# First scan of a two-block layer: gram products of 128 columns, read matrices evacuated by ScalarE and GpSimd, one turn of the values per pair of rounds

## The edit

1. In odd rounds the values are not turned again: vN is now kept per pair of rounds (`vN[pair_of(n) % 2]`), turns_of(n) leaves out j=0, and turn_no counts seven turns per pair.
2. The grams g=0 and g=1 are now halves of one product of beta with alpha and rho together (128 columns: 64 of alpha, 64 of rho), chunks 0 to 3 in g=0 and 4 to 7 in g=1; g=3 and g=4 are the same with kappa. g=2 stays alpha.beta with 64 columns. Each of the four wide grams has 8 products of 128 columns.
3. DVE takes only the alpha half out of each wide gram: for g=0 and g=1 two predicated copies of 256 columns each (tri and invT0), for g=3 and g=4 one mask multiplication of 256 columns (ka). g=2 is one predicated copy of 512 columns. That makes 7 evacuations per round.
4. ACT copies the rho half of each wide gram unmasked into m_rb or m_rk (4 copies of 256 columns, after the turns' copies and ahead of xs).
5. POOL multiplies m_rb and m_rk by their mask in place (mask_reads, two operations of 128x512), after `reads` of the same round and ahead of the bonus operations and of `rates` for the next round.
6. The waits follow: the PE's first gram waits for rho; ACT reads g=0 and g=1 after DVE has read them; DVE reads g=3 and g=4 after ACT has; xs waits for all seven evacuations; the outputs wait for the masked read matrices.

```
 def gram(n, g):      # VectorE
     dve.wait_ge(grams, 5 * n + g + 1)
+    if g == 2:
+        dve.copy_predicated(units(inv0[n % 2]), pick_of(n, 2), units(bank[GRAM_BANK[g]][:, :])).then_inc(gram_out, 1)
+        return
+    lo = g % 3
+    out = bank[GRAM_BANK[g]][:, :].rearrange("p (c w t) -> p c w t", w=2, t=RC)[:, :, 0, :]
+    if g < 2:
+        for to, which in ((tri, 0), (invT0, 1)):
+            dve.copy_predicated(quarter(to[n % 2], lo), tiled(picks[:, rev_of(n) * 3 + which, :], 4), out).then_inc(gram_out, 1)
     else:
-        to = (ka, m_rb[n % 2], m_rk[n % 2])[g - 2]
-        dve.tensor_tensor(units(to), out, tiled(mask_of(n, 0 if g == 2 else 1), 2 * TT), ALU.mult).then_inc(gram_out, 1)
+        dve.wait_ge(read_out, READ_EVACS * n + g)
+        dve.tensor_tensor(quarter(ka, lo), out, tiled(mask_of(n, 0), 4), ALU.mult).then_inc(gram_out, 1)
...
+def mask_reads(n):   # GpSimd
+    for i, of in enumerate((m_rb, m_rk)):
+        pool.wait_ge(read_out, READ_EVACS * n + 2 * i + 2)
+        pool.tensor_tensor(units(of[n % 2]), units(of[n % 2]), tiled(mask_of(n, 1), 2 * TT), ALU.mult).then_inc(masked, 1)
...
 for n in range(1, ROUNDS):
     rates(n)
     reads(n)
+    mask_reads(n)
...
+for g, of in ((0, m_rb), (1, m_rb), (3, m_rk), (4, m_rk)):      # ScalarE
+    act.wait_ge(grams, 5 * n + g + 1)
+    if g < 2:
+        act.wait_ge(gram_out, EYES + GRAM_EVACS * n + 2 * g + 2)
+    of_reads = bank[GRAM_BANK[g]][:, :].rearrange("p (c w t) -> p c w t", w=2, t=RC)[:, :, 1, :]
+    act.activation(quarter(of[n % 2], g % 3), of_reads, ACT.Copy).then_inc(read_out, 1)
...
 def gram(n, g):      # TensorE
-    lhs, rhs = ((beta, alpha), (alpha, beta), (kappa, alpha), (beta, rho[n % 2]), (kappa, rho[n % 2]))[g]
+    if g == 0:
+        pe.wait_ge(ops_pool, 2 * n + 2)
+    elif g in turns_of(n) or g == 4:
+        pe.wait_ge(turn_out, turn_no(n, g - 1))
...
+        both = work[:, ALPHA_AT:RHO_AT + n % 2 + 1:RHO_AT + n % 2 - ALPHA_AT, :]
+        for i in range(4):
+            c = 4 * (g % 3) + i
+            for h in range(2):
+                mm = pe.matmul(to[half_rows(h), 2 * i * RC:2 * (i + 1) * RC].rearrange("p (w t) -> p w t", w=2), chunk(beta if g < 2 else kappa, c, h),
+                               both[half_rows(h), :, c * RC:c * RC + RC], start=True, stop=True)
...
 def xs_products(n):
-    pe.wait_ge(turn_out, 4 * n + 4)
-    pe.wait_ge(gram_out, GRAM_EVACS * (n + 1) + 4)
+    pe.wait_ge(turn_out, turn_no(n, 3))
+    pe.wait_ge(gram_out, EYES + GRAM_EVACS * (n + 1))
+    pe.wait_ge(read_out, READ_EVACS * n + 1)
...
 for n in range(ROUNDS):
     for j in range(4):
-        turn(n, j)
+        if j in turns_of(n):
+            turn(n, j)
         chain(n - 1, j)
```

More of the change, by code:

```diff
@@ L1106, in stage_rwkv_scan @@
         rho = own[6:8]
+        ALPHA_AT, RHO_AT = 3, 6
         alphaN, kappaN = own[8], own[9]
@@ L1139, in stage_rwkv_scan @@
         W_ALL = 4 * (NL - 1) + 2
-        GRAM_EVACS = 6
+        EYES, GRAM_EVACS, READ_EVACS = 6, 7, 4
+        turn_no = lambda n, j: 7 * (n // 2) + (4 + j if rev_of(n) else j + 1)
+        turns_of = lambda n: range(1, 4) if rev_of(n) else range(4)
+        quarter = lambda ap, lo: units(ap)[:, 4 * lo:4 * lo + 4, :]
         TURN_BANK, GRAM_BANK, END_BANK = (2, 3, 0, 1), (7, 2, 3, 0, 1), (7, 0, 1)
@@ L1440, in _ @@
                     early, late = early_late(n)
-                    for j, to in enumerate((vN[n % 2], alphaN, betaN[n % 2], kappaN)):
-                        act.wait_ge(turned, 4 * n + j + 1)
+                    for j in turns_of(n):
+                        to = (vN[pair_of(n) % 2], alphaN, betaN[n % 2], kappaN)[j]
+                        act.wait_ge(turned, turn_no(n, j))
                         act.activation(to, bank[TURN_BANK[j]][:, :], ACT.Copy).then_inc(turn_out, 1)
+                    for g, of in ((0, m_rb), (1, m_rb), (3, m_rk), (4, m_rk)):
[4 more added lines that the diff above has]
+                        act.activation(quarter(of[n % 2], g % 3), of_reads, ACT.Copy).then_inc(read_out, 1)
                     act.wait_ge(xs_full, n + 1)
@@ new lines, in gram @@
+                    if g == 2:
+                        for c in range(NC):
+                            for h in range(2):
+                                mm = pe.matmul(chunk(to, c, h), chunk(alpha, c, h), chunk(beta, c, h), start=True, stop=True)
+                    else:
+                        both = work[:, ALPHA_AT:RHO_AT + n % 2 + 1:RHO_AT + n % 2 - ALPHA_AT, :]
+                        for i in range(4):
+                            c = 4 * (g % 3) + i
+                            for h in range(2):
+                                mm = pe.matmul(to[half_rows(h), 2 * i * RC:2 * (i + 1) * RC].rearrange("p (w t) -> p w t", w=2), chunk(beta if g < 2 else kappa, c, h),
+                                               both[half_rows(h), :, c * RC:c * RC + RC], start=True, stop=True)
@@ L1507, in gram, with xs_products @@
+                    mm.then_inc(grams, 1)
+                def xs_products(n):
+                    pe.wait_ge(turn_out, turn_no(n, 3))
+                    pe.wait_ge(gram_out, EYES + GRAM_EVACS * (n + 1))
+                    pe.wait_ge(read_out, READ_EVACS * n + 1)
                     for c in range(NC):
                         for h in range(2):
-                            mm = pe.matmul(chunk(bank[GRAM_BANK[g]], c, h), chunk(lhs, c, h), chunk(rhs, c, h), start=True, stop=True)
-                    mm.then_inc(grams, 1)
@@ L1512, in xs_products @@
-                def xs_products(n):
-                    pe.wait_ge(turn_out, 4 * n + 4)
-                    pe.wait_ge(gram_out, GRAM_EVACS * (n + 1) + 4)
-                    for c in range(NC):
-                        for h in range(2):
-                            mm = pe.matmul(chunk(bank[7], c, h), chunk(ka, c, h), chunk(vN[n % 2], c, h), start=True, stop=True)
+                            mm = pe.matmul(chunk(bank[7], c, h), chunk(ka, c, h), chunk(vN[pair_of(n) % 2], c, h), start=True, stop=True)
@@ L1568, in end_products @@
                         for h in range(2):
-                            mm = pe.matmul(chunk(bank[END_BANK[2]], c, h), chunk(kappaN, c, h), chunk(vN[n % 2], c, h), start=True, stop=True)
+                            mm = pe.matmul(chunk(bank[END_BANK[2]], c, h), chunk(kappaN, c, h), chunk(vN[pair_of(n) % 2], c, h), start=True, stop=True)
                     mm.then_inc(end_full, 1)
@@ L1596, in y_of_chunk @@
                     for h in range(2):
-                        mm = pe.matmul(chunk(Y_BANK, c, h), chunk(vN[n % 2], c, h), chunk(m_rk[n % 2], c, h), start=False, stop=k == 0)
+                        mm = pe.matmul(chunk(Y_BANK, c, h), chunk(vN[pair_of(n) % 2], c, h), chunk(m_rk[n % 2], c, h), start=False, stop=k == 0)
                     if k >= 1:
```

19 lines of the change are left out of this document (8 added, 11 removed).

## What the kernel has to compute

```
S  <-  S * diag(decay_t)  +  (S a_t) b_t^T  +  v_t k_t^T
y_t =  S r_t
```

## Baseline

| what | us |
|---|---|
| median of 3 executions | 2828.38 |
| lowest and highest of them | 2825.18, 2829.2 |
| the profiled execution, its own time | 2831.49 |
| its span, first to last instruction | 2829.6 |
| PE busy over the span | 2400.0 (85%) |
| DVE, ACT, POOL busy over the span | 1566.6, 982.0, 931.7 |
| the scan's rounds 1 to 4, start to start | 30.45, 30.40, 30.40, 30.39 |
| round 0, from its second turn to the start of round 1 | 29.45 |

### Its profile

How to read it: one execution, slowest core, us unless ns; L and a number is a source line. 1 busy time by engine, 2 the same in 40 slices (tenths; PEclk the granted TensorE clock), 3 DMA queues, 4 the chain that set the end, 5 groups by cost and what they waited for, 6 DMA issues and landing times. The chain is left out here.

```text
span 2829.6 us, 45665 instructions
## 1 busy us (share of the span) xinstructions
PE 2400.0 (85%) x17210; PEld 1381.1 (49%) x17210; DVE 1566.6 (55%) x3598; ACT 982.0 (35%) x2562; POOL 931.7 (33%) x766
## 2 busy tenths in 40 slices
PE   6998979998899997777777777777779979889996
PEld 3544669985645443322233222332248878643333
DVE  6665555545666666666676766766554463430002
ACT  2121643333333333332333333333244332443333
POOL 0000021212243445545545555545520152223331
PEclk9999989998999999999999999999999966889998
DMA  9952100011499999999999999999942310379994
GB/s 372 365 175 92 67 16 5 4 57 67 182 395 405 379 390 407 421 421 413 421 416 412 415 419 409 418 409 418 416 185 82 119 39 2 125 285 362 375 358 168
DMA packets 174636, 770.15 MB, mean 272 GB/s; under 512 B 33728, under 2 KB 51792, under 8 KB 95056
## 3 DMA queue, kind: packets, MB, share of 16 engines
q0 software_dynamic: 87552, 545.34, 47.5%
q1 hardware_dynamic: 68176, 183.94, 17.4%
q10 hardware_dynamic: 18688, 37.95, 3.7%
HBM read 815.37 MB, written 16.78 MB: 294 GB/s over the span
## 5 line engine op out<-in xcount | busy, mean ns | idle before, releaser
L2157 PE MATMUL bank<-expert_rows,diagonals 128*128 128x512 f32 x1656 | 789.5, 615 | 203.0 <-ACT diagonals L2049 200.7
L1943 POOL DMA_INDIRECT expert_rows<-in_uv,expert_idx x414 | 531.2, 1283 | 579.1 <-PE bank L2157 478.2
L1978 DVE SCALAR_TENSOR_TENSOR expert_rows<-expert_rows,h_rows 128x1024 f32<-128x1024 f32 x414 | 507.7, 1226 | 342.8 <-DMA expert_rows<-in_uv,expert_idx 340.2
L2157 PEld LDWEIGHTS bank<-expert_rows,diagonals 128*128 128x128 f32 x1656 | 305.0, 194 | 635.3 <-ACT diagonals L2049 334.4
L2038 ACT ACTIVATE expert_act<-expert_dot 128x2 f32<-128x2 f32 x256 | 52.0, 203 | 866.3 <-DVE expert_rows L1978 656.1
L2157 PE MATMUL bank<-weight_slots,diagonals 128*128 128x512 f32 x392 | 185.6, 617 | 57.4 <-ACT diagonals L2049 57.4
L2049 ACT ACTIVATE diagonals<-ident,expert_weight 128x128 f32<-128x128 f32 x512 | 173.5, 386 | 0.0
L1978 DVE SCALAR_TENSOR_TENSOR weight_slots<-weight_slots,h_rows 128x1024 f32<-128x1024 f32 x98 | 120.1, 1225 | 90.5 <-DMA weight_slots<-in_uv,expert_idx 87.8
L1943 POOL DMA_INDIRECT weight_slots<-in_uv,expert_idx x98 | 128.0, 1306 | 115.8 <-issue 61.0
L2157 PEld LDWEIGHTS bank<-weight_slots,diagonals 128*128 128x128 f32 x392 | 72.5, 194 | 167.7 <-ACT diagonals L2049 87.0
L594 DVE TENSOR_TENSOR w_lo<-weight_slots,w_hi 128x384 fp32r<-128x384 f32 (+3 forms) x120 | 79.8, 671 | 131.4 <-ACT w_hi L545 131.2
(11 more groups left out here) (530 smaller groups left out, 3981.9 us busy)
## 6 DMA issues: line engine op xcount, KB each, us to landing
expert_w<-in_experts SPq DMA_DIRECT2D x55, 1024.0 KB, 12.1
expert_w_more<-in_experts SPq DMA_DIRECT2D x41, 1024.0 KB, 10.0
mod_w<-in_ada_w ACTq DMA_DIRECT2D x17, 2048.0 KB, 11.6
mod_w<-in_ada_w SPq DMA_DIRECT2D x7, 2048.0 KB, 16.1
weight_slots<-in_w_in SPq DMA_DIRECT2D x6, 2048.0 KB, 17.6
weight_slots<-in_w_in SPq DMA_DIRECT2D x8, 1536.0 KB, 7.4
att_bias<-in_att_bias SPq DMA_DIRECT2D x8, 1024.0 KB, 6.2
weight_slots<-in_w_out SPq DMA_DIRECT2D x4, 2048.0 KB, 10.9
```

Source lines behind the costliest of these rows:

```text
L1943: pool.indirect_dma_start(rows[j], None, core.dram["uv"], bass.IndirectOffsetOnAxis(idx[:, t, column:column + 1], 0)).then_inc(arrived[j], 16)
L1978: dve.scalar_tensor_tensor(out=u, in0=u, scalar=1.0, in1=hN[:, t, :], op0=ALU.mult, op1=ALU.mult, accum_out=dot[:, j:j + 1]).then_inc(dott ...
L2157: mm = pe.matmul(bank[2 * (t % 2) + half][:, :], diag[:, j, :], rows[slot_of(n)][:, D + half * S:D + half * S + S], start=column == 0, sto ...
```

## A guess before measuring

PE's list was taken to bound each round. Round 0 +0.96, rounds 2, 4, 6 +2.35 each, odd rounds +0.58 each: together +10.3 us, median 2838.5 us (+0.36%); eight-in-ten range 2830 to 2845.

## Timing with the edit

The edit hardly moved the run time (+0.4%).

The changed kernel takes 2841.43 us as the median of 7 executions (2838.76 to 2846.01), beside 2829.2 us for the kernel before (7 executions, 2825.18 to 2835.25). The ratio is 1.004 with a 95% interval of 1.0028 to 1.0053: slower by 0.4%, some 11 us. The profiled execution has a span of 2841.1 us against 2829.6. From the start of the first prefix sum to the start of the last gains, the scan takes 264.8 us where it took 254.4: +10.3 of the +11.5 us lie in it.

The account below looks back on a forecast made before the run.

Parts of the forecast that it names:

- The wait of xs: Ahead of the xs products, ACT's copy then DVE's mask of g=4 in series: +0.84 us a round without POOL collisions.
- Removed turn: At the start of odd rounds, one turn less is 0.94 us of PE work: net -0.77 us in each of 4 rounds.
- Wide grams: PE's 128-column grams take 0.89 us against 0.94: -0.05 for each of 4, -0.2 us a round.
- Rival 2: Wide products run at the small products' floor, 0.47 us a gram: -5.9 us, 2822.5 us; chance 8%.
- Masks in the gram stage: POOL's first mask holds up the chain's two-input DVE operation, so xs starts +0.25 us later in rounds 1 to 7.
- Rival 1: POOL does not hold up the short chain operation, only the xs wait counts: +3.8 us, 2832.2 us; chance 25%.
- Masks after xs: POOL's second mask and bonus operation hold up the chain's half step after xs: +0.26 us for w.
- Bonus and rates next to each other: In rounds 2, 4, 6 POOL's second bonus operation and `rates` hold up DVE's prefix sum and small copy: +1.0 us each.
- Round 5: Taken like the other odd rounds, xs wait and POOL collisions less the saved turn: +0.58 us.
- Round 0: No chain there; only the later start of xs counts: +0.96 us.

## Review

### Why the prediction was right, and where it wasn't

The forecast was +10.3 us in the scan and 2838.5 us; the scan grew by 10.3 us and the median is 2841.4. The direction and the main mechanism (xs waits for ACT and DVE in series, and POOL's masks get in DVE's way) are as forecast. That the scan agrees to a tenth is luck, for errors cancelled: rounds 2, 4 and 6 came out 1.8 us below the forecast together, round 0 1.5 below, rounds 1, 3 and 7 0.2 below, and round 5 3.5 above. Part of that is chance of the one execution traced: the low clock of round 5 lasted 6.8 us there and 3.4 in the five other kernels that have it there. With 3.4 the round would be near the 35.8 of the kernels without masks or with late ones, and the scan up by some 9 us (an estimate from their traces).

- **The wait of xs** was laid out at +0.84 us without collisions; it is +0.87 (6.12 against 5.25), shown alone by the kernels with masks left out and late. It is the 1.12 us of ACT's 0.38, DVE's 0.42 and three hand-overs, less the 0.25 that the wide grams save. In round 0: +0.96 forecast, +0.99 measured.
- **Removed turn**: -0.77 forecast, -0.64 measured. The chain's first state started 0.1 us after the gains had ended, where I had put it next to them.
- **Wide grams**: 0.89 us forecast, 0.88 measured. Rival 2, the small products' floor, is out: 128 columns cost 110 ns a pair.
- **Masks in the gram stage**: +0.25 forecast, +0.05 measured (+0.32 in round 1). L1265 was held up as forecast, 0.83 us instead of 0.27. But I let g=3's and g=4's evacuations queue up behind it one after the other, at the full pitch, and ACT's copy, which they had to await anyway, covers most of it. Rival 1 said that L1265 would not be held up: it is, yet in this stage its price was nearly the rival's.
- **Masks after xs**: +0.26 forecast for w of level 0, +0.12 measured (2.24 against 2.12).
- **Bonus and rates next to each other** in rounds 2, 4, 6: +1.0 forecast, +0.67 measured (16.69 against 16.02). The copy L1192 stood for 1.09 us as said, but the prefix sum ahead of it was done 10.5 us after gram 0, where I had it at 10.8. With all three, even rounds cost 1.75 us instead of 2.35.
- **Round 5** is the step that the forecast lacks: +0.58 forecast, +4.1 measured. The turn that I took out as PE's work was also PE's only work while DVE computed the reciprocal. The saving there was nil (0.64 missing). PE now stood for 3.50 us instead of 2.6, and the clock fell; putting the turn back in that round kept it up and gave 2.94 us, of which 2.54 lie where the clock had been low. This I had in hand: the 2.6 us wait for DVE is in the waits of the kernel before, and the forecast took all odd rounds as alike.
- **Round 0** came out 0.5 us shorter, not 0.96 longer. The 0.99 of xs is there, but a stretch of 3.4 us at half clock at its end, in the trace before (405 us), is missing after; it had cost 1.54 us (4.34 against 2.80 for the end products).

With 0.2% as the bound, slower had 0.62 of the chances; the measured interval lies above it. The rule of the Trainium skill that the forecast drew on (SBUF — State Buffer, "Who interferes with whom") is borne out in kind: the two-input L1265 stood beside POOL's masks, while L1258 and L1229, which read PSUM, kept their 0.27 and 0.41 us. I had counted the held-up copy of 8 columns (L1187, L1192 after) as agreeing with that rule; it has one input, so the rule as I gave it does not cover it, though it stood all the same. The rule prices the operation that is held up, not the path.

### What to carry to other kernels

Moving work from a busy engine to idle ones adds hand-overs, and what counts is the last one ahead of the engine that bounds: here two evacuations of one bank in series in front of xs cost 1.12 us a round, more than all that the change took off, and putting independent work of the bounding engine behind them wins half a microsecond of it back, with the masks late as well 0.84. In this kernel POOL's masks cost the path nothing, but for 0.3 us in the last round, once they stood away from the DVE operations near the path that read only SBUF: the chain's held part, the prefix sum and its small copy. Look for such a place in the list before moving work there. And before removing work from the bounding engine, look at the round in which it waits for somebody: there the work was a filling, and here the clock fell when it was gone.

### What the runs showed of the hardware that was not expected

- **A longer wait and the clock.** In every kernel with the turn taken out of round 5 and the reciprocal whole, PE stood for about 3.5 us there, and in every one of those six traces the granted clock went to 0.50 for 3.4 or 6.8 us. In the kernel before and in the one with the turn put back it stood for 2.6 us, and the clock stayed at 1.00.
- **A matter of the single execution.** The clock can also fall with PE at work: 23.9 us at 0.50 from 519 us in one execution, after 18.1 us of which PE was busy for 16.9; absent in another execution of the same kernel. It cost some 10 us, as much as the whole change. What brings it about stays open.
- **A gap and the clock after it.** The 3.4 us at half clock at the end of round 0 are in all seven traces in which round 0 has 4.67 or 4.72 us from gram 0 to xs, and in none of the six in which it has 5.66. The traces show the coincidence; no run tests why.
